# Order of the matmuls within a weight slab: all high-weight products first, then all low-weight ones

**Trace summary.** The page is one execution under the profiler, slowest core; times in us unless marked ns, Lnnn a source line. Parts: engine busy times, 40 slices in busy tenths (PEclk is TensorE's granted clock), DMA queues, the critical chain, the costliest instruction groups (busy, mean ns, idle before and its releaser), DMA issues.

```text
span 2440.6 us, 37616 instructions
## 1 busy us (share of the span) xinstructions
PE 2367.8 (97%) x13848; PEld 2064.6 (85%) x13848; DVE 1556.2 (64%) x1877; ACT 1163.3 (48%) x1540; POOL 114.3 (5%) x102
## 2 busy tenths in 40 slices
PE   7999999998989999999999999999999999999997
PEld 6888798887778888888888888888888888888886
DVE  6677667765655755587955666666655555655655
ACT  5444644464563443546555445544543543543542
POOL 0002202000001100000000000002000000000002
PEclk9999999999999999999999999999999999999999
DMA  6445354554434555455565555555655655565563
GB/s 222 157 157 171 130 184 162 173 163 131 138 112 141 200 186 181 156 173 176 178 199 185 193 187 183 192 188 171 197 186 186 186 186 188 182 190 189 179 193 112
DMA packets 116800, 424.81 MB, mean 174 GB/s; under 512 B 13183, under 2 KB 13463, under 8 KB 116680
## 3 DMA queue, kind: packets, MB, share of 16 engines
q1 hardware_dynamic: 113472, 413.19, 51.8%
q0 software_dynamic: 2112, 7.43, 1.0%
q10 hardware_dynamic: 1096, 2.49, 0.3%
HBM read 420.88 MB, written 2.18 MB: 173 GB/s over the span
## 4 chain that ended last, share of the span: by engine, by line
PE 88%; DVE 7%; ACT 4%; issue 1%; DMA 0%; ACTq 0%; DVEq 0%
PE GP L393 49%; PE GP L394 25%; PE GP L392 4%; DVE WL L1037 2%; PE GP L391 2%; ACT WH L725 1%; PE OP L506 1%; PE GP L383 1%; DVE H L1095 1%; PE GP L384 1%; PE GP L385 1%; PE PT L472 1%; PE LOG L490 1%; ACT H L757 1%; PE LOG L541 1%
## 5 line engine op out<-in xcount | busy, mean ns | idle before, releaser
L1037 DVE TENSOR_TENSOR WL<-RAW,WH 128x1024 fp32r<-128x1024 f32 x784 | 960.0, 1237 | 732.3 <-ACT WH L725 728.5
L393 PE MATMUL GP<-H,WH 128*128 128x512 f32 x3810 | 1368.3, 401 | 18.3 <-DVE WL L1037 14.9
L725 ACT ACTIVATE WH<-RAW 128x1024 fp32r<-128x1024 f32 x784 | 822.5, 1058 | 978.2 <-PE GP L394 619.1
L394 PE MATMUL GP<-H,WL 128*128 128x256 f32 x3810 | 1073.6, 282 | 0.0
L393 PEld LDWEIGHTS GP<-H,WH 128*128 128x128 f32 x3810 | 721.6, 189 | 190.5 <-issue 20.3
L394 PEld LDWEIGHTS GP<-H,WL 128*128 128x128 f32 x3810 | 726.4, 191 | 4.3
L393 PE MATMUL GP<-G,WH 128*128 128x512 f32 x1664 | 591.6, 399 | 4.2 <-DVE WL L1037 4.2
L394 PE MATMUL GP<-G,WL 128*128 128x256 f32 x1664 | 468.2, 281 | 0.0
L393 PEld LDWEIGHTS GP<-G,WH 128*128 128x128 f32 x1664 | 313.4, 188 | 79.5 <-issue 4.6
L394 PEld LDWEIGHTS GP<-G,WL 128*128 128x128 f32 x1664 | 315.2, 189 | 2.4
L1059 DVE TENSOR_TENSOR S<-GP,LO 128x512 f32<-128x512 f32 (+1 forms) x145 | 99.3, 685 | 8.9 <-ACT LO L737 8.1
(11 more groups left out here) (238 smaller groups left out, 1570.2 us busy)
## 6 DMA issues: line engine op xcount, KB each, us to landing
RAW<-w_dram SPq DMA_DIRECT2D x784, 512.0 KB, 3.5
B<-bias_rows POOLq DMA_DIRECT2D x14, 512.0 KB, 5.0
X<-x_dram ACTq DMA_DIRECT2D x4, 512.0 KB, 9.7
y_dram<-S SPq DMA_DIRECT2D x4, 512.0 KB, 2.6
ONEHOT<-onehot_dram ACTq DMA_DIRECT2D x1, 148.5 KB
small<-small_dram ACTq DMA_DIRECT2D x1, 130.0 KB, 3.9
ident<-const_dram ACTq DMA_DIRECT2D x1, 64.0 KB
bias_rows<-ROWS_SB POOLq DMA_DIRECT2D x1, 48.0 KB, 1.8
```

The source lines that it names most:

```text
L393: pe.matmul(o, wh, r2, start=start, stop=False, skip_group_check=True)
L394: return pe.matmul(o[:, 1, :], wl, r2[:, 0, :], start=False, stop=False, skip_group_check=True)
L725: act.activation(WH[:, slot], RAW[:, slot], ACT.Copy).then_inc(hi_ready, 1)
L1037: dve.tensor_tensor(WL[:, slot], RAW[:, slot], WH[:, slot].bitcast(F32), ALU.subtract)\
```

**Starting point.**

| what | value |
|---|---|
| median time | 2444.87 us |
| the profiled execution's own time | 2442.34 us |
| its span in the trace | 2440.6 us |
| TensorE matmul busy | 2367.8 us (97%) |
| TensorE weight load busy | 2064.6 us (85%) |
| VectorE busy | 1556.2 us (64%) |
| ScalarE busy | 1163.3 us (48%) |
| DMA, mean over the span | 174 GB/s |
| mean granted TensorE clock | 0.989 of full speed |
| chain that ended last, TensorE's share | 88% |

**Reference program.**

```python
h = rms_norm(x, norm_g) @ w_in            # every layer: wide input projections
...
return x + (jax.nn.silu(gate) * o) @ w_out  # every layer: output projections
...                                         # attention, pooling, convolutions and a recurrence between them
                                            # and a last MLP, 2048 -> 8192 -> 2048
```

**Change tried.** In gemm, the helper two is gone. A slab now waits for hi_ready, issues its eight wide matmuls (k outer, n inner), waits for lo_ready, and issues its eight narrow ones in the same order. The stop flag is on the narrow matmuls of the last contraction step.

```diff
-            def two(o, wh, wl, r2, start, stop):
-
-
-                if stop:
-                    pe.matmul(o[:, 1, :], wl, r2[:, 0, :], start=False, stop=False, skip_group_check=True)
-                    return pe.matmul(o, wh, r2, start=False, stop=True, skip_group_check=True)
-                pe.matmul(o, wh, r2, start=start, stop=False, skip_group_check=True)
-                return pe.matmul(o[:, 1, :], wl, r2[:, 0, :], start=False, stop=False, skip_group_check=True)
+            def take_high():
+
+                pe.wait_ge(hi_ready, sub.value + 1)
+                return sub.base % AHEAD
...
-                    slot = take_sub()
+
+
+                    slot = take_high()
                     wh = WH[:, slot].rearrange("p (k n) -> p k n", k=4)
                     wl = WL[:, slot].rearrange("p (k n) -> p k n", k=4)
                     for k in range(4):
-                        kt = 4 * j + k
                         for n in range(2):
-                            c = slice(n * P, (n + 1) * P)
-                            mm = two(ps[:, n], wh[:, k, c], wl[:, k, c], R2[:, k0 + kt],
-                                     start=(kt == 0), stop=(kt == nkt - 1))
+                            pe.matmul(ps[:, n], wh[:, k, n * P:(n + 1) * P], R2[:, k0 + 4 * j + k],
+                                      start=(j == 0 and k == 0), stop=False, skip_group_check=True)
+                    take_sub()
+                    for k in range(4):
+                        for n in range(2):
+                            mm = pe.matmul(ps[:, n, 1, :], wl[:, k, n * P:(n + 1) * P], R2[:, k0 + 4 * j + k, 0, :],
+                                           start=False, stop=(4 * j + k == nkt - 1), skip_group_check=True)
                     mm.then_inc(subs_used, 1)
```

**Estimate beforehand.** TensorE was taken to bound the kernel. 748 slabs at 0.06 us less save about 45 us, and the earlier start on the high weights 2 to 5 us, partly met again; expected 2402 us, range 2362 to 2448 us.

**Outcome.** The kernel now needs 0.72% less time.

The changed kernel takes 2425.55 us (median of 4 executions, 2424.04 to 2430.01), against 2443.73 us before in 4 executions: a ratio of 0.9928, with a 95% interval of 0.9916 to 0.9940. It is faster by 18.2 us, where 43 us were forecast.

The account below looks back on a forecast made before the run.

Parts of the forecast that it names:

- What bounds the kernel: Where the change acts, 2000 to 2100 us: TensorE busy without a gap at clock 1.00, VectorE and ScalarE busy about half.
- The cost of a slab before: From 568 matmuls in 2000 to 2100 us: about 0.352 us a wide-narrow pair, 2.82 us a slab of eight pairs.
- the size of the saving per slab: In each of 748 slabs: runs of eight make 2.76 us, 0.06 us less, so about 45 us go.
- the cost of a wide matmul: In runs of eight: 0.225 us from start to start, against 0.24 us in the usual order.
- The earlier start on the high weights: At TensorE's 7 waits for low weights, 19.1 us in all: some 1.2 us saved at each, 2 to 5 us on the whole.
- part of the saving would be met again at another wait: At the slab's second wait: what the earlier start on the high weights saves, 2 to 5 us, may be met again.
- The way to a slower time: Eight narrow matmuls can't hide weight loads: 0.13 us each, wide 0.235 us, slab 2.92 us, kernel about 2520 us.
- the prediction's milder case: Of the slower outcome, in runs of eight: narrow 0.12 us and wide 0.24 us, giving some 2455 us.

**Why the prediction had the direction right and the size wrong.**

The main cause of the gain is that TensorE's pace became the same everywhere, and quicker than it had been in the mean: 2793 ns a slab (eight matmuls of 512 columns, called wide, and eight of 256, called narrow) after 2813 ns. Wide and narrow matmuls that alternate one by one hold one of two self-keeping rhythms, 2776 or 2825 ns a slab. The kernel before was in the slower one in 448 of the 639 slabs that have no other matmul in them, and in the quicker one in 141. Eight of one size after eight of the other take 2793 ns in 594 of the 639. So 448 slabs won about 32 ns each (14.2 us), and 141 lost about 17 ns each (2.5 us), 11.7 us in all. With the new order alone, and the old single wait, the kernel took 2431.8 us against 2445.07 us before: of the 18.2 us, 12 to 13 belong to the order, and 5 to 6 to the split wait.

- What bounds the kernel: right. The prediction read TensorE as busy without a gap at a granted clock of 1.00, and most of the gain did come from its pace; VectorE and ScalarE have the same work as before.
- The cost of a slab before, 2.82 us from 568 matmuls in 100 us: close to the mean of 2.813 us, but it hid two paces. A window of 100 us elsewhere (1250 to 1350 us) held 576 matmuls, and the prediction took the slower place for the whole.
- The step that failed is the size of the saving per slab, and in it the cost of a wide matmul: "if that holds for runs of eight, a slab costs 8 x (0.225 + 0.12) = 2.76 us". The 0.225 us for a wide matmul came from the borders of blocks (0.23 and 0.22 us from start to start), where only two wide ones stand together and the second has a narrow one behind it. In runs of eight the wide steps are 233, 236, 228, 233, 231, 227, 227 and 227 ns, 230 in the mean; the narrow ones, 119 ns in the mean, came as forecast. So a slab costs 2.793 us and not 2.76, and the saving is 0.020 us a slab from 2.813 us where 0.06 was forecast: 11.7 us over the 589 slabs of the two rhythms, where 45 us were forecast for all 748.
- The earlier start on the high weights was put at 2 to 5 us and was worth a little more. With the new order the kernel took 2431.8 us with the single wait and 2425.55 us with the split one, and the traces of the two differ by 5.2 us in the time in which TensorE has no matmul (73.9 and 68.7 us). The forecast that part of the saving would be met again at another wait held, though not at the second wait of the slab (0.4 us in all): at the start of the program TensorE waits 12.9 us for the activations where it had waited 13.9 us for the low weights.
- The way to a slower time, eight narrow matmuls that can't hide their weight loads, did not come about: narrow steps in runs stay at 120 ns. The sum of the prediction's milder case was wrong: a narrow matmul of 0.12 us and a wide one of 0.24 us make 2.88 us a slab and, by the same working, about 2490 us, not 2455. These two are also no more than the steps of the slow rhythm, rounded up (116.7 and 236.7 ns in the mean).
- Two other readings of the gain fell. With four matmuls in a row adding into one PSUM bank the kernel took 2426.33 us, as with the change, so the bank of the neighbour is not it. With runs of two instead of eight, and the single wait, it took 2429.02 us at 2787 ns a slab, so it isn't that a change of size costs time either; of the orders tried, only single alternation has the slow rhythm.

What stays open is what in TensorE makes the two rhythms, and what decides which of them a stretch of pairs enters. Pairs throughout, without the reversed order that the kernel before had at each block's end, kept the fast rhythm from 790 to 827 us and, behind a stall, the slow one in 508 of the 514 slabs of either rhythm that follow; ten executions of that kernel spread from 2440.61 to 2452.94 us. An order that holds alternating pairs in the fast rhythm all through would cost 17 ns a slab less than the change, by the means above; none was tried.

**What to carry to other kernels.**

Cost matmuls by the distance from start to start, over a whole repeating pattern and at several places of the trace, since the same instructions can run at two paces at the same clock; two neighbours at a seam don't give the pace of a long run. Where matmuls of two sizes alternate, try issuing them in runs: runs of two and of eight gave one steady pace here (2787 and 2793 ns a slab). Splitting a wait helps only up to the next operand that arrives late: 13.9 us of waiting at the start became 12.9 us.

**What the runs showed of the hardware.**

A pair of a wide and a narrow matmul doesn't shrink in full with the clock. At a granted clock of 0.50, that is 1.2 GHz, in the kernel before:

```profile
603.50:606.50 3.00, 3.00 (x11) 2.51 (x10) 0.00 (x0) 0.23 (x2) 0.00 (x0) 0.50 0.00 0
```

```profile
604.15 0.63 PE L393 MATMUL GP<-H,WH 128*128 128x512 f32 x1
604.58 0.41 PE L394 MATMUL GP<-H,WL 128*128 128x256 f32 x1
604.79 0.63 PE L393 MATMUL GP<-H,WH 128*128 128x512 f32 x1
```

A pair takes 0.64 us there, and its 768 columns make 1.2 columns per ns; 30 of the 34 such pairs that lie wholly in stretches recorded at that clock take 640 or 641 ns, so the two rhythms don't show. At 1.00, that is 2.4 GHz, the same pair takes 347 or 353 ns, where half of 0.64 us would be 320 ns: 27 to 33 ns a pair don't scale, and the two rhythms differ by 6 ns of that rest.

The Trainium skill, in the page "TensorE: Matmul & The Clock Gate", section "Back-to-back issue gap", gives the gap of an isolated 512-column matmul at the full clock as about 216 ns; it says that in a stream with weight loads the spacing is set by both operations, and puts it at about 131 ns. The stream here doesn't come near that: with a weight load for every matmul, 512 columns took 224 to 241 ns and 256 columns 112 to 120 ns in nearly all steps of this kernel's float32 streams. What of that the weight loads cause isn't shown, since no run here is without them.
